# Last group of two expert stages: order of tile 0's down products, tile 1's gate and tile 1's VectorE steps

### What does this kernel compute?

```python
def first_block(x, positions, ...):
    for layer in range(DEPTH):                      # DEPTH = 2
        ...                                         # mixer
        x = layer_norm(DEEPNORM_ALPHA * x + mix, ln_mix_g[layer], ln_mix_b[layer])
        ffn = hierarchical_moe(x, ...)              # each expert: (silu(x @ gate) * (x @ up)) @ down
        x = layer_norm(DEEPNORM_ALPHA * x + ffn, ln_ffn_g[layer], ln_ffn_b[layer])
    return x
```

### Which lines change?

TensorE does slices 4 and 5 of tile 1's gate, then tile 0's down products, then the gate's slices 6 and 7; tile 0's results are scattered behind these, and tile 1's up product follows in one piece. ScalarE copies tile 0's first half of the results ahead of tile 1's SiLU and the table load behind it. On VectorE the last step of tile 0's norm is cut into two halves of 512 columns, and the copy of tile 1's transposed hidden rows (`second_transposed`) stands between the two.

```diff
                         hidden_T_of_tile(0)
-                        hidden_of_tile("gate", 1, 4, KT, gate)
+                        hidden_of_tile("gate", 1, 4, 6, gate)
                         pe.wait_ge(pwT_act, g + (G * L + 1))
                         down_of_tile(0, 0)
                         down_of_tile(0, 1)
-                        hidden_of_tile("up", 1, 0, 2, up)
+                        hidden_of_tile("gate", 1, 6, KT, gate)
                         scatter(0, 0, 0)
                         scatter(0, 0, 1)
-                        hidden_of_tile("up", 1, 2, KT, up)
+                        hidden_of_tile("up", 1, 0, KT, up)
                         add_residual(L, 1, 0)
                         hidden_T_of_tile(1)
                         add_residual(L, 1, 1)
...
                     ac(PWT[:, 0, :], BANK[2][:, 0:S], ACT.Copy).then_inc(pwT_act, 1)
+                    outputs(g, 0, LAST_DOWN_BANK)
                     act.wait_ge(chunk_done, g * per_group + (chunk_no(L, 1, True) + 1))
                     ac(SG[:, CH // 2:CH], BANK[0][:, CH // 2:CH], ACT.Silu).then_inc(silu_done, 1)
                     nc.scalar.preload_act_table_set("natural_log_exp_and_others")
-                    outputs(g, 0, LAST_DOWN_BANK)
                     rstd_from(1 if L == 0 else 3, (0,))
...
-            def normalise(k, kind, dst, t, from_psum=False, before_last=None, after_half=None):
+            def normalise(k, kind, dst, t, from_psum=False, second_tile=None, second_transposed=None, after_half=None):
...
-                if before_last:
-                    before_last()
+                if second_tile:
+                    second_tile()
                 if kind == "layer":
-                    stt(dst[:, t, :], X[:, t, :], rstd[:, t:t + 1], NORM[:, k % 2, 1, :], ALU.mult, ALU.add).then_inc(normed, 1)
+                    for cols in (slice(0, CH), slice(CH, D)) if second_transposed else (slice(0, D),):
+                        i = stt(dst[:, t, cols], X[:, t, cols], rstd[:, t:t + 1], NORM[:, k % 2, 1, cols], ALU.mult, ALU.add)
+                        if second_transposed and cols.start == 0:
+                            second_transposed()
+                    i.then_inc(normed, 1)
...
-            def norm_1(t, before_last=None, then=None):
-                normalise(1, "layer", X, t, from_psum=True, before_last=before_last)
-                if then:
-                    then()
+            def norm_1(t, second_tile=None, second_transposed=None):
+                normalise(1, "layer", X, t, from_psum=True, second_tile=second_tile, second_transposed=second_transposed)
...
-            def norms_3_and_4(t, before_last=None, then=None):
-                normalise(3, "layer", X, t, from_psum=True, before_last=before_last)
-                if then:
-                    then()
+            def norms_3_and_4(t, second_tile=None, second_transposed=None):
+                normalise(3, "layer", X, t, from_psum=True, second_tile=second_tile, second_transposed=second_transposed)
                 statistics(t, (0, 1))
```

### What does the profiler show before the change?

How to read it: one execution, slowest core, us unless ns; L and a number is a source line. 1 busy time by engine, 2 the same in 40 slices (tenths; PEclk the granted TensorE clock), 3 DMA queues, 4 the chain that set the end, 5 groups by cost and what they waited for, 6 DMA issues and landing times.

```text
span 1142.9 us, 15878 instructions
## 1 busy us (share of the span) xinstructions
PE 1058.1 (93%) x6490; PEld 527.8 (46%) x6490; DVE 401.9 (35%) x1070; ACT 221.1 (19%) x509; POOL 1.0 (0%) x6
## 2 busy tenths in 40 slices
PE   9999999999999999999999999987878897789996
PEld 6555455554786455554655544423222332224231
DVE  5776463114556654114736734101100010001003
ACT  2045341111024432111131522101000000001011
POOL 0000000000000000000000000000000000000000
PEclk9999999999999999999999999999988999899999
DMA  9878478977943378996836738999999999999995
GB/s 320 185 199 292 174 266 357 421 329 251 339 163 132 122 275 346 421 381 208 322 130 228 290 136 290 386 430 425 428 429 426 428 430 427 428 430 428 399 424 231
DMA packets 84997, 363.66 MB, mean 318 GB/s; under 512 B 23138, under 2 KB 28612, under 8 KB 61892
## 3 DMA queue, kind: packets, MB, share of 16 engines
q1 hardware_dynamic: 84132, 362.59, 81.3%
q10 hardware_dynamic: 800, 0.17, 0.1%
HBM read 361.69 MB, written 1.05 MB: 317 GB/s over the span
## 4 chain that ended last, share of the span: by engine, by line
PE 67%; DMA 23%; DVE 6%; ACT 1%; issue 1%; SPq 1%; DVEq 0%
DMA weights<-in_expert_w_down_dram 16%; PE bank L1471 13%; PE bank L1025 6%; PE bank L1003 6%; PE bank L1535 5%; PE bank L1583 5%; DMA weights<-in_expert_w_up_dram 4%; PE bank L1515 4%; PE bank L1684 3%; PE bank L1015 2%; PE bank L1812 2%; PE bank L1403 2%; PE bank L1957 2%; PE bank L1242 2%; DMA weights<-in_expert_w_gate_dram 1%; PE bank L1917 1%
## 5 line engine op out<-in xcount | busy, mean ns | idle before, releaser
L1471 PE MATMUL bank<-weights,mixed 128*32 128x512 f32 x992 | 226.3, 610 | 31.3 <-DMA weights<-in_expert_w_gate_dram 17.9
L1471 PEld LDWEIGHTS bank<-weights,mixed 128*32 128x32 f32 x992 | 63.1, 112 | 181.1 <-issue 169.6
L1025 PE MATMUL bank<-weights,mixed 128*128 128x512 f32 x192 | 89.8, 602 | 0.0
L1003 PE MATMUL bank<-weights,x_transposed 128*128 128x512 f32 x192 | 89.2, 601 | 0.0
L1535 PE MATMUL bank<-weights,work 128*32 128x512 f32 x464 | 62.1, 670 | 25.5 <-DMA weights<-in_expert_w_down_dram 21.0
L3098 DVE TENSOR_TENSOR work<-work,bank 64x512 f32<-64x512 f32 (+1 forms) x22 | 15.0, 682 | 157.7 <-PE bank L1471 156.0
L2285 ACT ACTIVATE work<-bank 128x512 f32<-128x512 f32 (+1 forms) x32 | 19.0, 594 | 229.5 <-PE bank L1535 190.7
L3000 DVE COPY work<-bank 64x512 f32<-64x512 f32 (+1 forms) x30 | 20.7, 690 | 117.0 <-PE bank L1535 75.1
L1684 PE MATMUL bank<-work,heads_transposed 128*128 128x512 f32 x120 | 56.0, 607 | 4.6 <-ACT work L2285 4.6
L1471 PE MATMUL bank<-weights,projected 128*64 128x256 f32 x512 | 57.0, 381 | 0.0
L3005 DVE COPY work<-bank 128x256 f32<-128x256 f32 (+1 forms) x22 | 10.8, 493 | 127.4 <-PE bank L1487 127.4
(11 more groups left out here) (464 smaller groups left out, 1405.8 us busy)
## 6 DMA issues: line engine op xcount, KB each, us to landing
weights<-in_expert_w_gate_dram SPq DMA_DIRECT2D x28, 2048.0 KB, 16.9
weights<-in_expert_w_up_dram SPq DMA_DIRECT2D x28, 2048.0 KB, 17.7
weights<-in_expert_w_down_dram SPq DMA_DIRECT2D x24, 2048.0 KB, 19.1
weights<-in_moe_w_down_dram SPq DMA_DIRECT2D x16, 2048.0 KB, 14.7
weights<-in_moe_w_gate_dram SPq DMA_DIRECT2D x14, 2048.0 KB, 13.0
weights<-in_moe_w_up_dram SPq DMA_DIRECT2D x12, 2048.0 KB, 15.2
weights<-in_sb_w_in_dram SPq DMA_DIRECT2D x6, 2048.0 KB, 19.5
weights<-in_w_in_dram SPq DMA_DIRECT2D x6, 2048.0 KB, 16.2
```

Source lines behind the costliest of these rows:

```text
L1003: i = mm(BANK[bank or 6 + t][:, :], XT[:, kt, t * P:(t + 1) * P], w[:, kt, :], start=kt == 0, stop=kt == KT - 1)
L1025: i = mm(BANK[bank][:, :], mixT[:, kt, t * P:(t + 1) * P], w[:, kt, :], start=kt == 0, stop=kt == KT - 1)
L1471: i = mm(b[n_slots * c:n_slots * (c + 1), e * F:(e + 1) * F], x[:, kt, q * n_slots:(q + 1) * n_slots], extra_weights(c, kt) if outside els ...
```

### What were the times without the change?

| | before |
|---|---|
| median of three runs | 1144.0 us (1143.91 to 1144.96) |
| span of the profiled execution | 1142.9 us |
| TensorE (PE) busy | 1058.1 us, 93% |
| VectorE (DVE) busy | 401.9 us, 35% |
| ScalarE (ACT) busy | 221.1 us, 19% |
| chain that ended last | PE 67%, DMA 23%, DVE 6% |
| last group of L = 0 | about 251 to 282 us |
| last group of L = 1 | about 511 to 543 us |

### Did it help?

New time over old: 1.0033, so close to no change.

| | before | after |
|---|---|---|
| median of eight runs | 1143.99 us (1143.80 to 1144.96) | 1148.71 us (1145.72 to 1150.12) |
| ratio | | 1.0033, 95% interval 1.0024 to 1.0041 |
| span of the profiled execution | 1142.9 us | 1145.8 us |

A forecast was written before the change was run, and what follows sets the result against it. A chain through VectorE was taken to set the end of both stages' last group; the late shift costs 1.6 us in each, so 1144.0 + 3.2 = 1147.2 us, between 1143.2 and 1149.5.

The forecast's parts named there:

- The load is issued 3.4 us later: Both stages' last group: gate ends behind tile 0's down products, so the norm's scale and shift load issues 3.4 us later.
- The shift takes 6.7 us to land, so the norm begins 1.95 us later than before, and tile 1's down products 1.6 us later, in each stage: Tile 0's closing norm: shift lands at about 274.4, past 1.5 us slack; half step gives 0.3 us back.
- What the change gains without the wait is 1.2 us a stage: VectorE's earlier sum and halved norm step alone would start tile 1's down products about 1.2 us sooner per stage.
- The next mixer's weights come later but in time: Loads for the next mixer: weights come 3.4 us later but are there before they are used, no cost.

### Why was the prediction right on the whole, and where its sum was not?

The forecast was 1147.2 us, slower by 3.2; measured were 1148.7 us, slower by 4.7 by the medians and by 3.8 (2.7 to 4.7) by the ratio of all runs. The main cause is the one that was forecast: the load of the closing norm's scale and shift waits for the end of tile 1's gate, because part of the gate's weights lies in the buffer that they go to; the change moves the gate's end behind tile 0's down products, and the norm of tile 0, on which tile 1's hidden rows wait, then stands waiting for the shift. It is shown from both sides. With the whole change in place and only the wait for the shift moved to the step that uses it, the kernel took 1142.5 us, 1.7 us under before. With the old order and only the load let go 3.4 us later, it took 1149.2 us, 5.1 us over before. What the wait costs is in part idle time of TensorE and in part its slower clock behind that idle time, and the second part was not in the forecast.

In the steps below, times in a stage are measured from the SiLU of tile 0's gate on ScalarE, which the change leaves where it was.

- *The load is issued 3.4 us later.* Right: 3.43 us in both stages.
- *The shift takes 6.7 us to land, so the norm begins 1.95 us later than before, and tile 1's down products 1.6 us later, in each stage.* Here the sum failed in the first stage: it carried the 6.7 us over to a load issued later. Let go at the old place, the shift took 6.7 us and, in the kernel before with only the norm's last step cut in two, 6.4 us there; let go 3.4 us later, it took 5.1 us in the changed kernel and 5.0 to 5.5 us in five other executions with the late load. The norm began 0.40 us later (273.80 - 256.87 against 272.43 - 255.90), and the down products 0.06 us later. In the second stage, where a third row of 512 KB is issued right behind the two, the shift took 6.5 us, the norm began 1.80 us later, and the down products 2.50 us later, of which some 1.0 is the clock; without it they would have begun about 1.5 us later, close to the 1.6.
- *What the change gains without the wait is 1.2 us a stage.* Right: with the shift waited for later, tile 1's down products began 1.22 and 1.23 us sooner than in the kernel before. The cut of the norm's last step alone made the kernel 0.9 us faster (0.1 to 2.3).
- *Missing from the sum: TensorE's clock.* The prediction reckoned the longer idle of TensorE as idle and nothing more. It grew from 1.17 us to 1.58 and 2.98 us, and behind the longer one the granted clock fell from 1.00 to 0.50, that is from 2.4 to 1.2 GHz: tile 1's transposes, residual and down products took 6.49 us in place of 4.94. In another execution it fell in both stages and cost 4.6 us. With two matmuls whose results nothing reads put into the idle time, the clock stayed at 1.00 and the kernel took 1147.4 us, where the changed kernel beside it, in four runs, took 1149.4. The Trainium skill, "TensorE: Matmul & The Clock Gate" (Part 1, "What's actually happening"), says that the array runs at 1.2 GHz once it has been idle and at 2.4 GHz when busy; the traces agree with the two levels.
- *The next mixer's weights come later but in time.* Right for the change as it is: its first products wait for no weights. Where the wait for the shift is taken away, they wait 0.7 us longer than before in the second stage.
- *As a reading of the whole:* that the total came near is luck in part, as two errors of opposite sign met: a first-stage wait that was too long by some 1.5 us, and a fall of the clock that was left out. In the two traces of the changed kernel the late shift, less what the change gains, delays the down products by about 1.5 and 1.8 us in both stages together, against the 3.2 forecast; the clock adds about 1.6 and 4.6 us.

How much the clock costs in one execution and how long the shift is on its way vary. The runs of the changed kernel spread over 4.4 us; with the wait for the shift moved they spread over 2.0 us, but the 30 runs of the kernel before beside them over 3.5 us, so what makes the spread is not shown. Two more things stay open. One is why the load in the first stage lands quicker when it is issued later: from 2 to 6 us behind the shift's issue the DMA engines moved 148, 188, 121 and 223 GB/s, one us after the other, in the kernel before and 365, 178, 283 and 350 in the changed one, and what held them up is not shown. The other is the remaining loss of the kernel with two extra matmuls: its down products began 1.3 us late in the profiled execution (both stages together), while its median is 3.5 us over before. Against the trace of before that execution was 0.8 us late at the first of these two stages already and took 0.5 us longer in the third expert stage; the change touches neither, and no trace shows why.

### What carries over to other kernels?

When work is reordered, look at what its end releases besides the next matmul: here a buffer borrowed for weights, and through it a load that had only 1.5 us of slack. Split a wait by what each step reads: the first step of the norm needs the scale alone, and waiting for the shift later turned a loss of 4.7 us into a gain of 1.7. Waiting late is what the Trainium skill's "DMA: Bandwidth & Descriptors" (Rules for kernel authors) asks for ("wait on its semaphore late"), and the run with the later wait agrees. And a wait of TensorE costs more than its length if the clock falls behind it, so look at the granted clock in the stretch that follows.

### What did the runs show of the hardware?

The granted clock fell to 0.50 in or just behind idle times of TensorE of 1.96 to 2.98 us, and fell later, during the down products, behind one of 1.51 us and a second of 0.29; it stayed at 1.00 behind one of 1.58 us, and in the stages looked at behind single ones of 1.2 us and less. The length of the last idle time alone doesn't tell whether it falls. One float32 matmul of 128x512 whose weights are 128x128 leaves two records, 0.43 us apart: two of them filled 1.88 us of the timeline, four 3.60 us, that is 0.86 us for each further one. In the first of the two stages the second of two loads of 512 KB over all 128 partitions landed after 6.4 to 6.7 us when issued at about 264 us, and after 5.0 to 5.5 us when issued some 3.4 us later, with the same loads behind it.
